# First state-space block written into the merge operand, and 18 weight conversions placed apart in the planned order

**Trace summary.** One profiled execution on the slowest core, in us unless ns is written; L12 is line 12 of the kernel. 1 busy time (PEld: TensorE's weight loads), 2 busy tenths in 40 slices (PEclk: granted clock), 3 DMA queues, 4 the chain that ended last, 5 costly groups with the idle time before them and its releaser, 6 DMA issues.

```text
span 1516.0 us, 24224 instructions; the slowest of 8 cores (1487.5 to 1516.0 us)
## 1 busy us (share of the span) xinstructions
PE 1148.9 (76%) x6786; PEld 528.6 (35%) x6902; DVE 964.6 (64%) x1572; ACT 817.1 (54%) x1248; POOL 271.0 (18%) x1056
## 2 busy tenths in 40 slices
PE   0657673337728789987878997865987899997999
PEld 0323442114303334433333442322433344443444
DVE  3657956797616777877878898778787722133111
ACT  3544344446715767667758776786888444023110
POOL 1000011442202322322411232223121000000000
PEclk9977896555868989998888999986998899998999
DMA  8896053999993413434231342331222223492321
GB/s 180 173 178 106 15 79 54 126 127 114 148 207 128 157 59 118 162 105 145 93 122 62 108 148 84 113 128 46 98 102 70 101 84 112 158 336 104 140 97 56
DMA packets 52051, 179.77 MB, mean 119 GB/s; under 512 B 9344, under 2 KB 21888, under 8 KB 41344
## 3 DMA queue, kind: packets, MB, share of 16 engines
q1 hardware_dynamic: 43184, 148.98, 29.8%
q0 software_dynamic: 8736, 29.24, 16.5%
HBM read 189.02 MB, written 43.52 MB: 153 GB/s over the span
## 4 chain that ended last, share of the span: by engine, by line
PE 43%; issue 11%; DVE 10%; ACT 9%; DMA 4%; POOL 4%; DVEq 0%; ACTq 0%; POOLq 0%; SPq 0%
PE psall L1522 14%; PE psall L1491 8%; PE psall L1536 7%; ACT arena L1570 4%; PE psall L1406 3%; DVE arena L1787 3%; PE psall L1502 2%; DMA ys_scratch<-arena 2%; ACT arena L1587 2%; PE psall L1403 2%; PE psall L1418 2%; DVE arena L1804 1%; ACT arena L1558 1%; DMA arena<-qi_scratch 1%; POOL arena L1909 1%
## 5 line engine op out<-in xcount | busy, mean ns | idle before, releaser
L1570 ACT ACTIVATE arena<-arena 128x1024 uint8<-128x1024 f32 (+6 forms) x224 | 303.7, 1356 | 114.8 <-POOL arena L1910 108.4
L1787 DVE TENSOR_SCALAR_CACHE_REDUCE arena<-arena 128x896 uint8<-128x896 f32 (+6 forms) x224 | 314.2, 1407 | 77.6 <-POOL arena L1910 75.1
L1522 PE MATMUL psall<-arena 128*128 128x512 bf16 x1381 | 320.8, 385 | 9.1 <-ACT arena L1644 5.1
L1491 PE MATMUL psall<-arena 128*128 128x512 bf16 x749 | 182.4, 399 | 33.8 <-DMA arena<-ys_scratch 26.2
L1522 PEld LDWEIGHTS psall<-arena 128*128 128x128 bf16 x1408 | 136.8, 99 | 175.4 <-issue 21.6
L1587 ACT ACTIVATE arena<-psall 128x1024 bf16<-128x1024 f32 x136 | 138.5, 1018 | 95.1 <-PE psall L1406 94.7
L1536 PE MATMUL psall<-arena 128*128 128x512 bf16 x688 | 161.1, 384 | 5.8 <-DVE arena L1865 2.8
L1908 POOL TENSOR_SCALAR arena<-arena 128x2 int32<-128x2 f32 x210 | 53.2, 254 | 513.2 <-DVE arena L1787 346.5
L1491 PEld LDWEIGHTS psall<-arena 128*128 128x128 bf16 x768 | 76.7, 102 | 133.1 <-issue 56.6
L1865 DVE TENSOR_TENSOR arena<-arena,psall 128x512 bf16<-128x512 f32 x88 | 60.0, 686 | 89.4 <-PE psall L1522 75.4
L1418 PE MATMUL psall<-arena 128*128 128x65 bf16 x1088 | 61.3, 204 | 55.6 <-ACT arena L1587 55.2
(11 more groups left out here) (243 smaller groups left out, 1604.7 us busy)
## 6 DMA issues: line engine op xcount, KB each, us to landing
arena<-wgu_scratch SPq DMA_DIRECT2D x44, 1024.0 KB, 4.8
arena<-wm_scratch SPq DMA_DIRECT2D x32, 768.0 KB, 6.8
arena<-x SPq DMA_DIRECT2D x32, 512.0 KB, 6.8
arena<-wd_scratch SPq DMA_DIRECT2D x16, 1024.0 KB, 5.3
arena<-wo_scratch SPq DMA_DIRECT2D x8, 1024.0 KB, 4.9
y<-arena SPq DMA_DIRECT2D x32, 256.0 KB, 2.4
arena<-wd_scratch SPq DMA_DIRECT2D x8, 768.0 KB, 4.3
wgu_scratch<-w_ffn_gate POOLq DMA_DIRECT2D x5, 1024.0 KB, 62.7
```

Of the source, the lines that this page charges most:

```text
L1491: i = e.matmul(bank(st), lhsT=w[:, o0 + 128 * kc:o0 + 128 * kc + 128], rhs=src[:, kc, :], start=(kc == 0), stop=(kc == n - 1))
L1522: i = e.matmul(bank(st), lhsT=w[:, kc, :], rhs=XB[:, kc, :], start=(kc == 0), stop=(kc == 7))
L1570: e.activation(out=jk[:, 0:width(qt)], in_=isc[qt], func=AF.Sign, bias=bias, accum_out=CNT[:, k, 1:2]).then_inc(ca.sem, ca.up((k, j)))
L1787: e.tensor_scalar(out=jk[:, 0:width(qt)], in0=isc[qt], scalar1=thr, scalar2=float(KSEL - width(PAIR[k][1])), op0=ALU.is_ge, op1=ALU.add, a ...
```

**Starting point.**

| | us |
|---|---|
| time, median of 3 runs (lowest to highest) | 1527.09 (1524.04 to 1527.99) |
| profiled execution, its own time | 1517.51 |
| its span, slowest core (all cores) | 1516.0 (1487.5 to 1516.0) |
| TensorE, matmuls | 1148.9 busy (76%) |
| VectorE | 964.6 busy (64%) |
| ScalarE | 817.1 busy (54%) |
| GpSimd | 271.0 busy (18%) |
| granted TensorE clock, mean of the slowest core | 0.865 |

**Reference program.**

```python
# per batch entry: x (2048, 1024)
h = rms(x, norm1_g);  proj = h @ w_in
u, q, k, v, qi, ki, wi, gates = split(proj)
y_ssm = s5_branch(u, ...)        # state space; ends with:
    y = gelu(y);  y = y * sigmoid(y @ w_glu + b_glu)      # (2048, 512)
y_att = dsa_branch(q, k, v, qi, ki, wi)   # per 128 queries: top-256 keys by an index score, softmax over them
g_ssm, g_att = split(gates)
merged = sigmoid(g_ssm) * (y_ssm @ w_proj_ssm) + sigmoid(g_att) * (y_att @ w_proj_attn)
x = x + merged @ w_out
h2 = rms(x, norm2_g)
x = x + (silu(h2 @ w_ffn_gate) * (h2 @ w_ffn_up)) @ w_ffn_down
```

**Modification.** The product of the gating step for block 0 (`yo`, four instructions) is written into `YS` and not into `ysT`. The store and the reload of block 0 are gone, with the semaphore waits that belonged to them: the first m0 waits for the fourth `yo` product. The stores and reloads of blocks 1 to 3 stay. In the planner, each of the main phase's conversions but the first is placed at least 13 us (of planned time) after the one before; no wait is added to the program for it, it is a matter of GpSimd's order alone. Since the planner orders all steps by its own times, the order on the other engines can shift as well.

```diff
--- before.py
+++ after.py
@@ -332,10 +332,10 @@
         add("PE", "gl", ("gl", n), 4 * MM, [("ye", 3, 3)], prio=0.6, ring="PR", freer=("gs", n))
         add("ACT", "gs", ("gs", n), 0.62, [("gl", n)], prio=0.6, ring="GG", freer=("yo", n))
         add("DVE", "yo", ("yo", n), 0.75, [("gs", n)], prio=0.6)
-    for b in range(4):
+    for b in range(1, 4):
         add("SP", "spy", ("spy", b), 2.5, [("yo", 4 * b + 3)], prio=0)
     for i in range(N_CONV_A, len(CONVS)):
-        add("POOL", "cv", ("cv", i), 0.85, [("cv", i - 1)] if i > N_CONV_A else [], prio=1, apart=0.0 if i > N_CONV_A else 0.0)
+        add("POOL", "cv", ("cv", i), 0.85, [("cv", i - 1)] if i > N_CONV_A else [], prio=1, apart=13.0 if i > N_CONV_A else 0.0)
 
     loads = weight_loads()
     slot_last = {}
@@ -365,12 +365,13 @@
     for b in range(NBLK):
         tail = b == NBLK - 1
         add("SP", "xn", ("ldxn", b), 6.0, [("u", b - 1, 21)] if b else [("ym", 15)], prio=1)
-        add("SP", "ys", ("ldys", b), 3.0, [("m0", b - 1, 7)] if b else [("spy", 0)], prio=1)
+        if b:
+            add("SP", "ys", ("ldys", b), 3.0, [("m0", b - 1, 7)], prio=1)
         for t in range(4):
             add("SP", "x", ("ldx", b, t), 3.0, [("sty", b - 1, 1, t)] if b else [("spy", 3)], prio=2)
         for oc in range(8):
             w = ("mg", b, oc)
-            add("PE", "post", ("m0", b, oc), 4 * MM, [w, ("ldys", b)], prio=3, ring="PR", freer=("mp", b, oc, 0))
+            add("PE", "post", ("m0", b, oc), 4 * MM, [w, ("ldys", b) if b else ("yo", 3)], prio=3, ring="PR", freer=("mp", b, oc, 0))
             add("PE", "post", ("m1", b, oc), 8 * MM, [("ldxn", b)], prio=3, ring="PR", freer=("mt", b, oc, 0))
             add("PE", "post", ("m2", b, oc), 4 * MM, [("ya", 4 * b + 3)], prio=3, ring="PR", freer=("mp", b, oc, 1))
             add("PE", "post", ("m3", b, oc), 8 * MM, [], prio=3, ring="PR", freer=("mt", b, oc, 1))
@@ -1480,7 +1481,10 @@
                     _, b, oc = st
                     w = weights(("mg", b, oc)) if kind == "m0" else w_slot(("mg", b, oc))
                     if oc == 0 and kind == "m0":
-                        e.wait_ge(ys_in.sem, 16 * (b + 1))
+                        if b:
+                            e.wait_ge(ys_in.sem, 16 * b)
+                        else:
+                            e.wait_ge(ysd.sem, ysd.at(3))
                     if oc == 0 and kind == "m1":
                         e.wait_ge(xn_in.sem, 16 * (b + 1))
                     if oc == 0 and kind == "m2":
@@ -1768,7 +1772,8 @@
                     e.wait_ge(gl_th.sem, gl_th.at(n))
                     if n == 0:
                         e.wait_ge(y_mm.sem, y_mm.at(15))
-                    e.scalar_tensor_tensor(out=ysT[:, oc, csl(b)].rearrange("p (m j) -> p m j", j=16), in0=gbuf(("gs", n)).rearrange("p (j m) -> p m j", j=16), scalar=1.0,
+                    yd = ysT[:, oc, csl(b)] if b else YS[:, oc, :]
+                    e.scalar_tensor_tensor(out=yd.rearrange("p (m j) -> p m j", j=16), in0=gbuf(("gs", n)).rearrange("p (j m) -> p m j", j=16), scalar=1.0,
                                            in1=ygT[:, oc, :, 32 * b:32 * b + 32].rearrange("p j m -> p m j"), op0=ALU.add, op1=ALU.mult).then_inc(ysd.sem, ysd.up(n))
                 elif kind == "mk":
                     qt = st[1]
@@ -1964,7 +1969,7 @@
                     if b:
                         e.wait_ge(y_st[t].sem, 32 * b)
                     elif t == 0:
-                        for j in range(4):
+                        for j in range(1, 4):
                             e.wait_ge(sp_ys[j].sem, 32)
                     e.dma_start(out=X1[:, t, :], in_=x[tsl(4 * b + t), :]).then_inc(x_in[t].sem, 16)
                 elif kind == "sty":
```

**After the run.** New time over old: 0.990, so faster.

| | before | after |
|---|---|---|
| time, median of 4 runs each, us | 1525.57 | 1508.39 |
| lowest to highest, us | 1516.76 to 1527.99 | 1505.31 to 1509.8 |
| ratio, 95% interval | | 0.990 (0.986 to 0.994) |
| profiled execution, us | 1517.51 | 1509.8 |
| spans of the 8 cores, us | 1487.5 to 1516.0 | 1479.1 to 1508.2 |

The kernel is 17 us faster between the medians, 1.0% by the ratio. The forecast was 30 us, at 1497 us. The ratios, and the medians given further down, leave out executions in which the cores of one die ran at a lower granted clock and the whole took some per cent longer.

The account below looks back on a forecast made before the run. The prediction took the kernel to be bound by DMA, not an engine, at the seam. 24 + 3 + 7 - 4 - 4 - 2 = 24, plus some 6, made 30 us gained: 1497 us, range 1477 to 1515.

Parts of the forecast that it names:

- 24 us for it: Seam between state-space work and fused stage: removing the first block's store and reload gains 24 us of wait.
- 3 for the clock: First twelve merge matmuls, 5.22 us at the low clock: an unbroken stretch could give back 3 us.
- 6 for the stores and query loads behind it: After the seam: remaining stores find an emptier queue; with the query loads after it, some 6 us gained.
- 7 us at the stage's start: First query load, 13.71 us behind the burst: with one conversion ahead of it, 7 us gained.
- 4 us off for GpSimd's issues among the search steps: Threshold search: 17 issues of about 0.55 us on GpSimd fall among its steps, some 4 us lost on the path.
- 4 us off for conversions over the merge weights: At 440 to 520 us: conversions now overlap the merge weights, some 4 us lost.
- The forecast's rival: Spread conversions starve merge and gate weights until 530 us, reordered queues stall on the search: 1535 us; slower 0.07.
- 2 us off for the new order: After the seam: no large slack to swallow the advance, but the new order may lose some, 2 us off.

**Why the forecast had the direction and the main wait right, and the size too large.**

**What the time did.** The change made the kernel 17 us faster (1525.57 to 1508.39 us, ratio 0.990, 0.986 to 0.994). The forecast was 1497 us, a gain of 30, with a range of 1477 to 1515 us. The main cause of the gain is the wait at the seam between the state-space work and the merge: before, a 0.5 MB store and its reload, issued behind a burst of 18 weight conversions, held the first merge matmul until 39.4 us after the data existed (432.7 less 393.3 us, medians of the cores); after, it came 10.1 us behind them (405.4 less 395.3), with TensorE at other work in between. About half of what that is worth was lost to a third thing that the change did: it altered the planner's inputs, and so the order of all in-order queues. With the order of the kernel before kept on every engine and both parts of the change in, the kernel took 1488.14 us against 1519.05 (ratio 0.9785, 0.9732 to 0.9838; 31 us faster by the medians, 33 by the ratio). With a new order alone, the one that the spacing gives, and the round trip and the burst left as they were, it took 0.8% longer than before (1.0083, 1.0032 to 1.0135).

**The wait lies on the path almost whole: 24 us for it, 3 for the clock, 6 for the stores and query loads behind it.** Right in the main. With the order kept the first merge matmul came 12.8 us after the data and not 39.4, so the wait itself gave 27 us. It was read from three things in one stretch of the kernel before: TensorE, VectorE and ScalarE busy 0.00, 1.77 and 2.96 us of 20, so that nothing else moved either. Here a stretch in which all three all but stood still was worth its length. The clock term shows in the same twelve merge matmuls, in the kernel before and then with the order kept (slowest cores; L1491 and L1512 are the same line of the two programs):

```profile
445.08 5.20 PE L1491 MATMUL psall<-arena 128*128 128x512 bf16 x12 [26.23 <-DMA arena<-ys_scratch]
...
410.78 2.75 PE L1512 MATMUL psall<-arena 128*128 128x512 bf16 x12
```

They took 5.20 us at a granted clock of 0.50 (445 to 450 us) and 2.75 us at 1.00 (410 to 414 us), 2.5 us less. The 6 us were not measured by themselves. The three terms add to 33 us and the kernel with the order kept gained 31 to 33, but of that sum the runs show only the first two terms one by one.

**7 us at the stage's start, from a shorter query load.** Wrong. The load took 13.71 us before and 16.21 us after (slowest core of each), and the time from the main phase's first instruction to the fourth gated product is 146.1 us before and 146.4 after. The changed kernel still issues two conversions, at 258.0 and 258.6 us, and GpSimd's load of `w_glu` (0.5 MB) before them, and the DMA share from 258 to 280 us is 1.03. So two conversions and that load were enough to fill the engines here; the sixteen behind them did not make this load longer.

**4 us off for GpSimd's issues among the search steps, 4 us off for conversions over the merge weights.** Both too high as far as the runs can tell. With the order kept, the spaced conversions ran until 499.8 us (median of the cores) and the gain was still 31 to 33 us. On the slowest core TensorE was busy 19.89 and 17.28 us of 20 at 440 to 480 us, with DMA shares of 0.88 and 1.01. With the order of the changed kernel, burst and spacing took 1507.76 and 1508.39 us. The forecast's rival was that spread conversions starve the weights until 530 us and the reordered queues stall on the search, for 1535 us. Its first half did not come: no wait of TensorE for a weight stands between 470 and 545 us on core 0. Its second half came in part: TensorE waited 7.3 us for a mask that the search had to give first, and the gate matmuls began at 529.8 us.

**2 us off for the new order.** This is the step that failed, and the main one. The order cost some 17 us: 0.990 with it and 0.9785 without, of 1519 us (20 us by the medians, 1508.39 against 1488.14). That the forecast still came within 12 us of the time is in part luck. The 7 us that did not come and the 8 us taken off for costs that did not show nearly cancel, and what is left is the order. Where it goes shows in the medians of the cores:

```
us                                             before   changed   changed, order kept
4th gated product to feed-forward of block 0    231.7    235.2    205.7
  of that, TensorE without a matmul              51.6     44.9     26.4
search of pair 1 over at                        528.3    498.3    499.3
first gate matmul of block 0 starts at          522.6    529.8    493.8
search of pair 6 (the last) over at            1174.3   1166.2   1143.2
last output                                    1501.9   1492.9   1470.8
```

The new order puts attention of query tile 4 and index scores of tile 8 between the output projection of block 0 and its norm. TensorE then waits 7.3 us for a mask, on each of the 8 cores, and the gate matmuls start 36 us later than with the order kept. Of the 29.5 us that the first row shows, 18.5 are time without a matmul; the rest is TensorE at work, on steps put ahead and at a lower clock, and the runs do not part the two. Nor does the search gain: that of pair 1 is over at the same time (498.3 against 499.3 us), and that of pair 3 (tiles 8 and 9, which those index scores serve) is over some 21 us later (the count behind it starts at 731.1 against 710.0). The two kernels differ by 22 us at the last output, 23 us at the end of the last search.

**Why the order moved.** The planner picks each engine's next step by its own estimate of when it can start. The direct write takes a transfer out of those estimates. The spacing of the conversions moves the planned weight loads as well, since conversions and loads use one modelled DMA resource. Run by itself, the planner's code gives planned ends of 1277.7 us (before), 1284.7 (changed), 1290.2 (direct write without spacing) and 1283.4 (spacing without direct write). It plans 7, 12.5 and 6 us more for the three new orders. Their cost on the chip, each against the same program parts in the order of the kernel before, was 17 us (0.990 against 0.9785), 28 us (0.9967 against 0.9785) and 13 us (1.0083 against 1). That is the same ranking at about twice the size, though the intervals, some 10 us either way, do not settle the ranking. The planner's estimates held nothing like a store of 33.5 us (it plans 2.5), so it could not see the wait that the change removes, but it did say that its orders got worse.

**The two parts overlap.** Either one alone removes most of the wait. With the spacing and the round trip kept, the first merge matmul came 18.6 us after the data (412.8 less 394.2 us). With the direct write and the burst kept, it came 10.1 us after (405.6 less 395.5 us). Judged by time, the direct write alone did nothing (0.9988, 0.9947 to 1.0029), with an order of its own, and the spacing alone came close to the full change (0.9921), with another. What the runs show within one order is this. With the round trip in place, the spacing gained some 25 us (1.0083 to 0.9921). With the direct write in place it gained nothing clear, in either of two orders (1507.76 us with the burst and 1508.39 with the spacing; 0.9988 and 0.9967). What the direct write gains within one order was never measured, nor was either part by itself in the order of the kernel before. So how the 31 to 33 us divide between them stays open, and it is not excluded that the spacing alone, in that order, would bring nearly all of it.

**Why a store of 0.5 MB takes 33 us.** The DMA queues of the kernel before, from 405 to 440 us on its slowest core (queue: packets, MB, share of 16 engines):

```profile
q0 software_dynamic: 522, 3.34, 72.4%
q1 hardware_dynamic: 1416, 2.51, 25.3%
```

q0 holds GpSimd's conversions, q1 everything of SyncE. The conversions have nearly three quarters of the engines' time. The store shares the rest with the two stores issued behind it and with loads issued before it that were still under way (1 MB of `xn_scratch` took 28.8 us, 0.75 MB of weights 39.3 us). The Trainium skill, "DMA: Bandwidth & Descriptors", section "Issuing engines are not separate DMA queues", says that transfers started by different engines run on the same 16 DMA engines and interleave; by these two rows, the trace agrees. From issue to landing the four stores and reloads took 4.6 to 33.5 us in the kernel before. Of the three stores and three reloads left, with spaced conversions, it was 3.2 to 21.7 us in the changed kernel and 3.3 to 12.9 with the order kept.

**What to carry to other kernels.**

Where a planner or scheduler writes the program, a small edit has a part that no diff shows: compare the order of every queue, and test the edit once with the old order kept, before its parts are judged. A wait in which all engines all but stood still was worth its whole length here, but only with the order behind it unchanged. Parts that remove the same wait don't add up: here each took most of it, and the order that came with each blurred what it was worth.

**What the runs showed of the hardware that was not expected.**

A full DMA share is no sign that the engines starve. With the first block written directly and the conversions still in one burst the share was 0.91 at 420 to 440 us and TensorE was busy 14.86 us of 20. With both parts in and the order kept it was 1.01 at 460 to 480 us and TensorE was busy 17.28. At the same level of share, 0.94, one transfer on the path had stopped TensorE in the kernel before. In these runs it mattered whether the transfer was needed at once: with the direct write and the burst the three stores left still took 29.6 us to land (median), and every step came as early as with the spacing, within 3.2 us.

The first query load at the start of the stage (64 KB) took no less behind two conversions (16.21 us) than behind the burst (13.71 us).

The granted clock follows the stop. On one core the mean from 480 to 540 us was 0.89 of full speed in the kernel before, with TensorE busy 48.80 us, and 0.74 in the changed one, with 42.10 us. Twelve merge matmuls took 5.20 us at 0.50, right behind a standstill of 26.2 us, and 2.75 us at 1.00 where TensorE had been at work. So what an order loses in waits it can lose again in slower matmuls.
